# Moving the second layer of an expert item ahead by one weight chunk, and the turn of its activated rows to the front of the next item

## The diff under test

In the loop over the items, the turn of the activated rows of item q - 1 goes from behind the first chunk of item q to the front of item q, ahead of its biases. The second layer of item q - 1 goes from behind the second chunk of item q to behind its first.

```diff
                 after = pe.value_load(item_i[0:1, bass.ds(q + 1, 1)], min_val=0, max_val=E - 1)
+                turn_hidden(q - 1)
                 biases(q)
                 pe.wait_ge(xgT_ready, q + 1)
                 hidden(0, e)
-                turn_hidden(q - 1)
+                outward(q - 1, before)
                 hidden(1, e)
-                outward(q - 1, before)
                 gather(q + 1)
                 hidden(2, e)
                 hidden(3, e)
```

## The program it belongs to

```python
def moe(h, w_router, b_router, w_expert_in, b_expert_in, w_expert_out, b_expert_out):
    ...
    logits = (xf @ w_router + b_router).astype(jnp.float32)
    top_val, top_idx = lax.top_k(logits, TOP_K)
    top_w = jax.nn.softmax(top_val, axis=-1)
    comb = jnp.sum(jax.nn.one_hot(top_idx, N_EXPERTS, dtype=jnp.float32) * top_w[..., None], axis=1)
    y = jnp.zeros((B * T, D), jnp.float32)
    for e in range(N_EXPERTS):
        hh = (xf @ w_expert_in[e] + b_expert_in[e]).astype(jnp.float32)
        gate = jnp.minimum(hh[:, :D_EXPERT], SWIGLU_LIMIT)
        lin = jnp.clip(hh[:, D_EXPERT:], -SWIGLU_LIMIT, SWIGLU_LIMIT)
        act = ((lin + 1.0) * gate * jax.nn.sigmoid(SWIGLU_ALPHA * gate)).astype(h.dtype)
        y = y + comb[:, e:e + 1] * (act @ w_expert_out[e] + b_expert_out[e]).astype(jnp.float32)
```

## Where the time went without the edit

| | us |
|---|---|
| median of three runs | 1579.28 |
| the profiled execution | 1579.36 |
| its span in the profile | 1577.6 |
| TensorE matmuls busy (82% of the span) | 1288.5 |
| TensorE weight loads busy, mostly beside the matmuls | 708.5 |
| VectorE busy | 368.8 |
| ScalarE busy | 210.0 |
| GpSimd busy | 184.1 |
| first layer's matmuls (3,136, lines 922), in the two groups of the page | 320.9 + 93.6 |
| second layer's matmuls (3,136, line 944) | 184.5 |

### Profiler output for the unedited kernel

How to read it: one execution, slowest core, us unless ns; L and a number is a source line. 1 busy time by engine, 2 the same in 40 slices (tenths; PEclk the granted TensorE clock), 3 DMA queues, 4 the chain that set the end, 5 groups by cost and what they waited for, 6 DMA issues and landing times.

```text
span 1577.6 us, 27430 instructions
## 1 busy us (share of the span) xinstructions
PE 1288.5 (82%) x10992; PEld 708.5 (45%) x10993; DVE 368.8 (23%) x743; ACT 210.0 (13%) x445; POOL 184.1 (12%) x281
## 2 busy tenths in 40 slices
PE   6999999988999989999966579666987666964593
PEld 2777887756878544444422224222433222321241
DVE  1023113432411242332321213112231112211123
ACT  3100222542100210111100001000010000000001
POOL 0140000110350001111110011101111001110010
PEclk9999999999999979999987889778998879887796
DMA  9776724999353556699999999999999999999993
GB/s 361 279 274 246 263 78 179 362 401 347 106 188 131 198 217 269 264 418 424 419 421 422 422 427 404 427 408 426 421 420 417 420 416 415 407 430 422 428 408 145
DMA packets 80778, 533.58 MB, mean 338 GB/s; under 512 B 7609, under 2 KB 12945, under 8 KB 53889
## 3 DMA queue, kind: packets, MB, share of 16 engines
q1 hardware_dynamic: 67330, 503.47, 77.9%
q0 software_dynamic: 13024, 28.72, 6.0%
q10 hardware_dynamic: 391, 0.93, 0.2%
HBM read 507.63 MB, written 28.01 MB: 340 GB/s over the span
## 4 chain that ended last, share of the span: by engine, by line
PE 54%; DMA 40%; DVE 4%; SPq 1%; issue 1%; ACT 0%; DVEq 0%; ACTq 0%; POOL 0%; POOLq 0%
DMA ring<-in_w_expert_in_dram 22%; PE ps L751 13%; PE ps L922 13%; PE ps L944 10%; DMA moe_ring<-in_w_expert_out_dram 10%; DMA vslot<-in_state_ret_dram 3%; PE ps L500 2%; DMA out_dram<-vslot 2%; PE ps L891 2%; PE ps L844 2%; PE ps L794 2%; DMA ring<-in_w_ada_dram 2%; PE ps L809 2%; PE ps L802 2%; DVE glu_l L1498 1%; DVE glu_g L1497 1%
## 5 line engine op out<-in xcount | busy, mean ns | idle before, releaser
L922 PE MATMUL ps<-ring,xgT 128*32 128x512 f32 x2352 | 320.9, 669 | 179.5 <-DMA ring<-in_w_expert_in_dram 179.5
L751 PE MATMUL ps<-hT,ring 128*128 128x264 f32 x1152 | 268.5, 391 | 3.0 <-DMA ring<-in_w_in_dram 1.6
L751 PEld LDWEIGHTS ps<-hT,ring 128*128 128x128 f32 x1152 | 218.4, 192 | 57.7 <-issue 17.7
L922 PEld LDWEIGHTS ps<-ring,xgT 128*32 128x32 f32 x2352 | 66.1, 117 | 316.8 <-DMA ring<-in_w_expert_in_dram 186.6
L944 PE MATMUL ps<-moe_ring,actT 128*32 128x256 f32 x3136 | 184.5, 385 | 4.7 <-DMA moe_ring<-in_w_expert_out_dram 4.2
L1485 DVE COPY xg<-ps 128x256 f32<-128x256 f32 x50 | 21.2, 425 | 548.4 <-PE ps L891 548.4
L944 PEld LDWEIGHTS ps<-moe_ring,actT 128*32 128x32 f32 x3136 | 100.5, 112 | 88.3 <-issue 21.0
L922 PE MATMUL ps<-moe_ring,xgT 128*32 128x512 f32 x784 | 93.6, 595 | 14.5 <-DMA moe_ring<-in_w_expert_in_dram 14.5
L1606 POOL CAST bias_sel<-ct 96x32 bf16 (+1 forms) x50 | 10.4, 208 | 650.1 <-issue 329.3
L891 PE MATMUL ps<-rows,picked 128*32 128x256 f32 (+1 forms) x1200 | 80.6, 382 | 1.6 <-ACT x_rows L1148 1.6
L1616 POOL DMA_INDIRECT moe_rows<-ostage,slot_u x49 | 76.9, 1569 | 36.1 <-issue 35.2
(11 more groups left out here) (273 smaller groups left out, 1096.0 us busy)
## 6 DMA issues: line engine op xcount, KB each, us to landing
ring<-in_w_expert_in_dram SPq DMA_DIRECT2D x96, 2048.0 KB, 12.1
moe_ring<-in_w_expert_out_dram SPq DMA_DIRECT2D x64, 2048.0 KB, 12.3
moe_ring<-in_w_expert_in_dram SPq DMA_DIRECT2D x32, 2048.0 KB, 14.8
ring<-in_w_in_dram SPq DMA_DIRECT2D x18, 2048.0 KB, 11.3
ring<-in_w_ada_dram SPq DMA_DIRECT2D x12, 2048.0 KB, 9.3
ring<-in_state_ret_dram SPq DMA_DIRECT2D x8, 1024.0 KB, 11.3
vslot<-in_state_ret_dram SPq DMA_DIRECT2D x8, 1024.0 KB, 12.8
out_dram<-ring POOLq DMA_DIRECT2D x8, 1024.0 KB, 9.1
```

What stands on the lines that cost most here:

```text
L751: mm = nc.tensor.matmul(ps[:, j, 0:T], ring[s][:, k, j * P:(j + 1) * P], hT[:, k, :], start=(k == 0), stop=(k == KC - 1))
L922: mm = nc.tensor.matmul(side(0, g), xgT[:, a, j * SLOTS:(j + 1) * SLOTS], w[:, a, g * COL:(g + 1) * COL], start=False, stop=(j == 3 and a ...
```

## Forecast, written ahead of the run

Weight loads bound one-item experts (29.5 us each); TensorE nearly equally fills two-item stretches and alone paces the stretch before 700. Terms of 10, 16 and 0 us made 26 us slower; predicted 1605 us, range 1583 to 1635.

## Measured

The kernel now needs 4.4% more time.

| | us, median | ratio to the kernel before, 95% interval |
|---|---|---|
| before | 1576.37 (4 runs, 1570.0 to 1580.25) | |
| with the change | 1646.88 (4 runs, 1640.58 to 1650.86) | 1.0438 [1.0404, 1.0473] |

The change makes the kernel 70.5 us slower. The profiled execution took 1650.86 us, and its span is 1649.0 us against 1577.6 us.

A forecast was written before the change was run, and what follows sets the result against it.

The forecast's parts named there:

- where the wait comes from: Front of each item: TensorE must wait for VectorE's activation of the item before, ending at 1224.36; biases began at 1222.91.
- the sum without the clock: Loop over 49 items: 10 us in 600:700, 16 us for eight crowded pairs, 0 for one-item experts; 26 us slower.
- The first term: Stretch 600:700, which TensorE paces alone: some 6.5 items at 1.5 us each, 10 us slower.
- The second: Crowded stretches, where experts have two items: eight pairs at 2 us net, 16 us slower.
- One-item experts: Items of experts with one item, bound by weight loads: the wait hides behind their loads, 0 us.
- an item grows by about 1.5 us: Each item: TensorE waits for the activation before the turn, adding about 1.5 us; the first chunk's buffer frees that much later.
- a possibility on the high side: TensorE: longer waits could also lower its clock, already 0.76 where it waits most; given no size.
- The strongest case against the forecast: Crowded experts: queue stays fed, earlier free second-layer buffers bring 30.6 to 29.5 us, 17 us less, 1562 us; faster 0.08.

## Afterwards

### Why the prediction was right in direction and too small

The forecast was slower, 1605 us, with 1635 us as the upper end; the kernel took 1646.88 us.

- **The main cause.** With the turn in front of an item, TensorE has to wait 2.17 us for the activation of the item before, where until then it waited 0.59 us and went on with the biases and the first weight chunk. Of the 70.5 us lost, about 31 us are the longer path through that wait, and about 40 us are TensorE's clock, which falls on account of it. Two matmuls on constants in that wait, which change nothing else, brought the granted clock from 700 to 800 us, a stretch where every expert has two items (crowded, for short), from 0.90 to 1.00 and the kernel to 1604.6 us, 30.8 us over the kernel before.
- **Right: where the wait comes from and that it lies on the path.** The forecast let an item grow by about 1.5 us, the time from the start of the biases to the end of the activation. For the wait itself that holds: the order of the kernel before with only the wait put in made an item at full clock 16.48 us instead of 14.77 us, 1.71 us more. That kernel also had most of the loss, 1638.08 us.
- **Right in the sum without the clock, in part by luck.** The sum was 26 us: 10 us for the items between 600 and 700 us, 16 us for eight pairs of items at 2 us net, and nothing for experts with one item. With the clock held up by the two matmuls, the crowded items took 39.4 us more and the items of one-item experts 9.7 us less, together 29.7 us. The first term was right: the seven items from 603 to 707 us in the kernel before grew by 9.9 us. The second was near because two errors offset each other: the other 19.8 us lie on twelve pairs, not eight, at some 1.65 us each. One-item experts lost nothing, as forecast, and even gave some time back.
- **The step that failed: "an item grows by about 1.5 us" as the whole growth, with a lower clock at nothing in the sum.** The mean crowded item grew by 2.86 us, from 15.30 to 18.16 us. The prediction named the clock as a possibility on the high side and put no price on it. The missing term is the chunk behind the wait and the start of the second layer: 16 matmuls of 128x512 took 3.43 us there and 1.89 us after the clock had come back.
- **The trace of the kernel before already showed that term.** At the end of the loop, with no next item to run, it waits for the activation in just this way. Two of TensorE's rows there, in order of time:

```profile
1542.92 0.66 PE L500 MATMUL ps<-ct,act 64*128 64x64 f32 x4 [2.17 <-DVE act L1506]
...
1544.13 2.82 PE L944 MATMUL ps<-moe_ring,actT 128*32 128x256 f32 x32 [0.33 <-ACT actT L1164]
```

  In a crowded item at full clock 32 such matmuls take 1.93 us. The wait of 2.17 us ahead of them is the one that the change puts into every item, and behind it they took 2.82 us. The items in which TensorE had waited for a new expert's weights show it too: their first chunk took 3.2 to 3.6 us in the 14 of 15 whose rows are complete, against 1.9 us in the crowded items of the same trace. To price a wait, look for a place in the trace that already has it, and read the rows behind it too.
- **The strongest case against the forecast did not come about.** It was that the loads stay fed and the earlier release of the second layer's buffers speeds up crowded experts. From 700 to 800 us the DMA share fell from 1.02 to 0.88, with TensorE's items longer and the buffers released later. The second layer moved alone, with the turn in its old place, cost some 18 us (1594.62 us): it then waits 0.32 us for ScalarE's copy, and in about half of the crowded items for its own weights, mostly 1 us or more. With the full change the idle time ahead of the second layer is 0.2 us in the whole run.
- **What stays open.** The change took 1646.88 us and the kernel with only the wait put in 1638.08 us, and their ratios to the kernel before overlap ([1.0404, 1.0473] and [1.0347, 1.0427]). Whether the moved second layer adds anything of its own beside the wait can't be told from these runs. Nor do they show why the same wait lowered the clock in all 32 crowded items with the change, and in only 20 of them when nothing was moved.

### What to carry to other kernels

Work that waits for another engine belongs behind work that does not: a turn that seems free behind a chunk brings a wait when it goes in front of it. Price such a wait with what follows it, because matmuls behind an idle stretch can run at the lower clock; here the clock cost about 40 us and the wait itself about 31 us. To tell the two apart, fill the wait with matmuls that nobody needs, a little shorter than the wait: what comes back is the clock, what stays is the wait.

### What the runs showed of the hardware

Behind a wait of 2.2 to 2.3 us, once in an item of 16 to 19 us that is otherwise nearly full, TensorE ran at its lower level: 16 matmuls took 3.63 us instead of 1.90 us. It did not do so each time. In the kernel with only the wait put in, the same wait left the clock up in 12 of 32 crowded items, while with the change all 32 took 17.46 us or more, where an item with the wait and the clock up takes 16.48 us. The Trainium skill, "TensorE: Matmul & The Clock Gate", section "What's actually happening", says that the throttled state is the default and activity releases it; the filled wait agrees, since matmuls whose product nobody reads brought the mean clock from 700 to 800 us from 0.90 to 1.00. Its section "A second HAM failure mode: psum-queue depth-cycling" tells of short idle times between groups of matmuls that come often enough to make the clock swing; here the durations of two chunks of one shape in one item, 3.43 us behind the wait and 1.89 us later, show such a swing.

Matmuls on the full array are dear in float32: four of 128x128 by 512 columns took 3.68 us at a granted clock of 1.00, 0.92 us each, while 16 of 512 columns with 32 weight columns each, on the four column strips, took 1.89 us together in the same item.
